# Experts' ends reordered, down bias moved into a combination by diagonal matmuls, two norms joined to it

## The edit

- Experts: the down bias and its loads, casts and matmuls are left out. In the first block the split x goes into the tile of the activations, so the second x is transposed before piece 4 and split after piece 6. In the last block the activations are split ahead of the last weight piece, and their transposition waits for `xf` only.
- Combination: the down bias of a tile is one product of the summed weights per expert with `b_down`; the four gathered tiles are added by matmuls with diagonal tiles of the weights. Row norm, second norm, its transposition and split follow in the same stage, row tile by row tile, and the ring of the projection's weights is begun in it.
- The stages `fn` and `n2` of the first layer fall away; the router's one-hot tile is kept until the combination.

```diff
 experts_stage
-                    biases((0, 1))
-                product(0, c, xT, c // 2, 2 + 2 * (c % 2))
-            pe.wait_ge(s["xg"], 32)
-            trans_x()
+                if c == 4:
+                    pe.wait_ge(s["xg"], 32)
+                    trans_x()
...
+                    biases()
+                product(0, c, aT, c // 2, 2 + 2 * (c % 2))
...
-                    if c == 19:
-                        biases((2,))
...
-            pe.wait_ge(s["xT"], last + 2)
+            pe.wait_ge(s["xf"], last + 2)
...
+            hi(0, 0)
-            x_out(1)
-            for c in range(11):
+            x_out(1, aT)
+            for c in range(1, 11):
                 hi(0, c)
...
+                if c == 6:
+                    act.wait_ge(s["xT"], 1)
+                    x_out(2, xT)
             sigmoid(1)
-            x_out(2)
...
+            a_out(last + 1)
             hi(last, 11)
-            act.wait_ge(s["brow"], last * 96 + 128)
-            nc.scalar.copy(bp[0:LO_ROW + 3, :], brow[:, :]).then_inc(s["bh"], 1)
-            a_out(last + 1)
...
+            a_lo(last + 1)
             lo(last, 11)
-            bias_lo(last + 2)
-            a_lo(last + 1)
 combine_stage, new: TensorE
+            pe.wait_ge(s["wf"], 1)
+            for t in range(NT):
+                last = nc.tensor.transpose(g.PS[0:NE, 7, t * P:(t + 1) * P], wf[:, t, :], g.ident[:, :])
...
+            for t in range(NT):
+                if t >= 2:
+                    pe.wait_ge(s["m"], t - 1)
+                for h in range(2):
+                    nc.tensor.matmul(sums(t)[:, h, :], wft[:, t * P:(t + 1) * P], bd[:, h * BANK:(h + 1) * BANK], start=True, stop=False)
+                for k in range(TOPK):
+                    n = t * TOPK + k
+                    pe.wait_ge(s["dg"], n + 1)
+                    pe.wait_ge(s["y"][n % R], 16 * (n // R + 1))
+                    for h in range(2):
+                        last = nc.tensor.matmul(sums(t)[:, h, :], dg[:, n, :], yg[:, n % R, h * BANK:(h + 1) * BANK], start=False, stop=k == TOPK - 1)
+                    last.then_inc(s["acc"], 1)
+                if t >= 2:
+                    pe.wait_ge(s["xn"], t - 1)
+                    for k in range(4):
+                        turn(t - 2, k)
...
+            pe.wait_ge(s["m"], NT)
+            for k in range(4, KD):
+                for t in range(NT):
+                    last = turn(t, k)
 combine_stage, new: ScalarE
+            for t in range(NT):
+                act.wait_ge(s["done"], t + 1)
+                root(0, t)
+                act.wait_ge(s["fin"], t + 1)
+                root(1, t)
+                act.wait_ge(s["rs2"], t + 1)
+                nc.scalar.mul(xn[:, t, :], g.x[:, t, :], rs[:, 1, t:t + 1]).then_inc(s["xn"], 1)
 combine_stage, new: VectorE
+            for n, (t, k) in enumerate(items):
+                nc.vector.tensor_scalar(dg[:, n, :], g.ident[:, :], r.wk[:, t, k:k + 1], None, ALU.mult).then_inc(s["dg"], 1)
+            dve.wait_ge(s["ldg"], 16)
+            for t in range(NT):
+                dve.wait_ge(s["acc"], TOPK * (t + 1))
+                nc.vector.tensor_tensor(acc[:, t % 2, :], sums(t).rearrange("p h n -> p (h n)"), gate[:, 1, :], ALU.mult).then_inc(s["m"], 1)
+                dve.wait_ge(s["m"], t + 1)
+                nc.vector.tensor_tensor(g.x[:, t, :], g.x[:, t, :], acc[:, t % 2, :], ALU.add).then_inc(s["done"], 1)
+                dve.wait_ge(s["rt1"], t + 1)
+                nc.vector.reciprocal(rs[:, 0, t:t + 1], rt[:, 0, t:t + 1]).then_inc(s["rs1"], 1)
+                dve.wait_ge(s["rs1"], t + 1)
+                nc.vector.scalar_tensor_tensor(out=g.x[:, t, :], in0=g.x[:, t, :], scalar=rs[:, 0, t:t + 1], in1=gr[:, :], op0=ALU.mult, op1=ALU.mult).then_inc(s["fin"], 1)
+                dve.wait_ge(s["rt2"], t + 1)
+                nc.vector.reciprocal(rs[:, 1, t:t + 1], rt[:, 1, t:t + 1]).then_inc(s["rs2"], 1)
 combine_stage, new: SyncE
+            sp.wait_ge(s["y"][(N - 5) % R], 16 * ((N - 5) // R + 1))
+            begin.begin(sp, g.ring)
```

More of the change, by code:

```diff
@@ L1607, in router_stage @@
         rc = st.sb("rc", [P, NT])
-        oh = st.sb("oh", [P, NT, TOPK, NE])
+        oh = r.oh
         mask = st.sb("mask", [P, NT, NE])
@@ L1778, in experts_stage @@
         aT = pair(st.sb, "aT", [P, KD, P])
-        brow = st.sb("brow", [LO_ROW + 3, D])
+        brow = st.sb("brow", [LO_ROW + 2, D])
         bp = st.sb("bp", [P, D], F32R)
-        sel = st.sb("sel", [P, 3, P], F32R)
+        sel = st.sb("sel", [P, 2, P], F32R)
         ga = st.sb("ga", [P, D])
@@ L1787, in experts_stage @@
         wg, wu, wd = (I[n][0].rearrange("e (p k) n -> e p k n", k=KD) for n in ("w_gate", "w_up", "w_down"))
-        bg, bu, bd = (I[n][0] for n in ("b_gate", "b_up", "b_down"))
+        bg, bu = (I[n][0] for n in ("b_gate", "b_up"))
         gate = g.PS[:, 2:4, :].rearrange("p b n -> p (b n)")
@@ L1819, in _ @@
                     sp.wait_ge(s["bz"], 1)
-                    for row, b in enumerate((bg, bu, bd)):
+                    for row, b in enumerate((bg, bu)):
                         bias(row, b, e0)
@@ L1830, in _ @@
                         bias(1, bu, en)
-                        bias(2, bd, ej)
                 for c in range(16, 20):
@@ L1836, in _ @@
                 piece(last, c, wd, el, c - 8)
-            sp.wait_ge(s["bl"], last + 1)
-            bias(2, bd, el)
         @blk.gpsimd
@@ L1881, in product, with biases @@
                 done.then_inc(s["used"], 1)
-            def biases(rows):
-                for row in rows:
+            def biases():
+                for row in range(2):
                     for h in range(2):
@@ L1924, in _ @@
             for c in range(8, 12):
-                if c == 11:
-                    pe.wait_ge(s["bl"], last + 2)
-                    biases((2,))
                 product(last, c, aT, c - 8, 6)
@@ L1940, in bias_hi, with x_out @@
             def bias_hi(n):
-                act.wait_ge(s["brow"], n * 96)
-                nc.scalar.copy(bp[0:LO_ROW + 3, :], brow[:, :]).then_inc(s["bh"], 1)
-            def x_out(n):
+                act.wait_ge(s["brow"], n * 64)
+                nc.scalar.copy(bp[0:LO_ROW + 2, :], brow[:, :]).then_inc(s["bh"], 1)
+            def x_out(n, to):
                 act.wait_ge(s["tx"], n)
@@ L1951, in x_out @@
                 act.wait_ge(s["xf"], n)
-                nc.scalar.copy(xT.hi[:, :, :], xf[:, :, :]).then_inc(s["xh"], 1)
+                nc.scalar.copy(to.hi[:, :, :], xf[:, :, :]).then_inc(s["xh"], 1)
             def a_out(n):
@@ L1994, in _ @@
                 hi(j, 20)
-                x_out(j + 3)
+                x_out(j + 3, xT)
                 hi(j, 21)
@@ L2016, in bias_lo, with x_lo @@
                 dve.wait_ge(s["bh"], n)
-                low = slice(LO_ROW, LO_ROW + 3)
+                low = slice(LO_ROW, LO_ROW + 2)
                 nc.vector.tensor_tensor(bp[low, :], brow[low, :], bp[low, :].bitcast(F32), ALU.subtract).then_inc(s["bl"], 1)
-            def x_lo(n):
+            def x_lo(n, to):
                 dve.wait_ge(s["xh"], n)
-                nc.vector.tensor_tensor(xT.lo[:, :, :], xf[:, :, :], xT.hi[:, :, :].bitcast(F32), ALU.subtract).then_inc(s["xT"], 1)
+                nc.vector.tensor_tensor(to.lo[:, :, :], xf[:, :, :], to.hi[:, :, :].bitcast(F32), ALU.subtract).then_inc(s["xT"], 1)
             def a_lo(n):
@@ L2042, in _ @@
             nc.vector.memset(brow[:, :], 0.0).then_inc(s["bz"], 1)
-            for row in range(3):
+            for row in range(2):
                 done = nc.vector.tensor_tensor(sel[:, row, :], g.ident[:, row:row + 1].to_broadcast([P, P]),
@@ L2046, in _ @@
             done.then_inc(s["sel"], 1)
-            x_lo(1)
-            for c in range(4):
+            lo(0, 0)
+            x_lo(1, aT)
+            for c in range(1, 4):
                 lo(0, c)
             bias_lo(1)
-            for c in range(4, 9):
+            for c in range(4, 7):
                 lo(0, c)
-            lo(0, 9)
-            lo(0, 10)
+            x_lo(2, xT)
+            for c in range(7, 11):
+                lo(0, c)
             clamp(8)
             activate(1)
-            x_lo(2)
             with dve.Fori(0, last) as j:
@@ L2072, in _, with combine_stage, sums, column @@
                 lo(j, 20)
-                x_lo(j + 3)
+                x_lo(j + 3, xT)
                 lo(j, 21)
                 lo(j, 22)
+            a_lo(last + 1)
             lo(last, 11)
-            bias_lo(last + 2)
-            a_lo(last + 1)
-def combine_stage(nc, g, r, ybuf):
-    R = 4
-    with Stage(nc, "cb", ["acc", "m", "done", "sq"], pool_dma=[("y", R)]) as st:
+def combine_stage(nc, g, I, r, ybuf, gate, gain, shift, dst, begin):
+    R, F, N = 8, 4, NT * TOPK
+    with Stage(nc, "cb", ["ldb", "ldg", "wp", "wf", "wt", "wft", "dg", "acc", "sum", "m", "done", "sq1", "rt1", "rs1", "fin", "sq2", "rt2", "rs2",
```

(115 more changed lines are left out.)

## The computation

```python
# 32 experts, 4 per token; clamp at 7, alpha 1.702
gate = min(h @ w_gate[e] + b_gate[e], 7);  up = clip(h @ w_up[e] + b_up[e], -7, 7)
y[e] = ((up + 1) * gate * sigmoid(1.702 * gate)) @ w_down[e] + b_down[e]
x = x + g2 * sum_k wk[t, k] * y[e(t, k)]         # wk: softmax over the 4 chosen
x = rmsnorm(x, final_norm_g)                      # end of the first block
h = rms_norm(x, g_attn) * (1 + sc_a) + sh_a       # beginning of the second
proj = h @ w_in_2[0]
```

## Baseline

| | |
|---|---|
| median of the timed runs | 4042.61 us |
| the profiled execution, its time / its span | 4046.57 us / 4044.7 us |
| granted TensorE clock, mean of the span | 0.938 |
| PE, DVE, ACT busy, share of the span | 90%, 67%, 48% |
| experts' stage, first to last weight product | about 1260 to 2505 us |
| there, 1890 to 2410 us: PE, DVE, ACT busy of 520 us | 520.0, 504.5, 434.4 |
| there: granted clock, DMA share, rate | 1.00, 0.98, 381 GB/s |
| two down-bias matmuls of a block (from 2406.95 us to the next start, 2407.40) | 0.45 us |
| first gather of the combination issued / last row sum added into x | 2510.3 / 2547.8 us |
| first matmul of the projection `pj` | 2579.8 us |
| 2520 to 2560 us: PE busy, granted clock | 0, 0.50 |

### Profiler output for the unedited kernel

One profiled execution on the slowest core, in us unless ns is written; L12 is line 12 of the kernel. 1 busy time (PEld: TensorE's weight loads), 2 busy tenths in 40 slices (PEclk: granted clock), 3 DMA queues, 4 the chain that ended last, 5 costly groups with the idle time before them and its releaser, 6 DMA issues. The chain is left out here.

```text
span 4044.7 us, 50446 instructions
## 1 busy us (share of the span) xinstructions
PE 3634.6 (90%) x18604; PEld 3058.6 (76%) x18604; DVE 2721.0 (67%) x3184; ACT 1961.3 (48%) x2544; POOL 467.5 (12%) x443
## 2 busy tenths in 40 slices
PE   4999999989986999999999996588799989778998
PEld 2779999967764888888888885467588767667876
DVE  4776666637446999999999997777555334753323
ACT  4533222222224888888888885237322232743222
POOL 0021111100000111011110011127000001720000
PEclk8989999999987999999999998789899999999999
DMA  4332000037426999999999996620255323012322
GB/s 163 107 136 114 1 1 0 0 116 258 153 102 232 362 384 386 379 378 379 378 386 383 379 378 237 240 58 32 88 182 177 123 67 82 32 42 84 99 89 68
DMA packets 263980, 733.53 MB, mean 181 GB/s; under 512 B 35151, under 2 KB 140303, under 8 KB 211351
## 3 DMA queue, kind: packets, MB, share of 16 engines
q1 hardware_dynamic: 250760, 681.43, 46.4%
q0 software_dynamic: 8192, 32.51, 2.4%
q10 hardware_dynamic: 4896, 17.83, 1.1%
HBM read 684.45 MB, written 52.76 MB: 182 GB/s over the span
## 5 line engine op out<-in xcount | busy, mean ns | idle before, releaser
L2013 DVE TENSOR_TENSOR ex_WP_lo<-ex_W,ex_WP_hi 128x2048 fp32r<-128x2048 f32 x408 | 919.0, 2286 | 45.0 <-ACT ex_WP_hi L1938 40.0
L1938 ACT CAST ex_WP_hi<-ex_W 128x2048 fp32r<-128x2048 f32 x408 | 766.3, 1910 | 181.4 <-PE PS L73 180.6
L71 PE MATMUL PS<-ex_WP_hi,ex_xT_hi 128*128 128x512 f32 x1088 | 428.9, 394 | 16.6 <-DVE ex_WP_lo L2013 8.3
L73 PE MATMUL PS<-ex_WP_hi,ex_xT_lo 128*128 128x512 f32 x1088 | 425.9, 391 | 0.0
L72 PE MATMUL PS<-ex_WP_lo,ex_xT_hi 128*128 128x512 f32 x1088 | 425.7, 391 | 0.0
L71 PE MATMUL PS<-lhT_hi,fu_WP_hi 128*128 128x512 f32 x704 | 280.9, 399 | 23.2 <-DVE fu_WP_lo L2677 23.2
L72 PE MATMUL PS<-lhT_lo,fu_WP_hi 128*128 128x512 f32 x704 | 278.8, 396 | 0.0
L73 PE MATMUL PS<-lhT_hi,fu_WP_lo 128*128 128x512 f32 x704 | 278.5, 396 | 0.0
L71 PEld LDWEIGHTS PS<-ex_WP_hi,ex_xT_hi 128*128 128x128 f32 x1088 | 205.6, 189 | 62.3 <-issue 17.2
L73 PEld LDWEIGHTS PS<-ex_WP_hi,ex_xT_lo 128*128 128x128 f32 x1088 | 205.4, 189 | 43.3
L72 PEld LDWEIGHTS PS<-ex_WP_lo,ex_xT_hi 128*128 128x128 f32 x1088 | 205.7, 189 | 40.8
(11 more groups left out here) (556 smaller groups left out, 8286.3 us busy)
## 6 DMA issues: line engine op xcount, KB each, us to landing
ex_W<-in_w_gate SPq DMA_DIRECT2D x136, 1024.0 KB, 7.4
ex_W<-in_w_up SPq DMA_DIRECT2D x136, 1024.0 KB, 7.7
ex_W<-in_w_down SPq DMA_DIRECT2D x136, 1024.0 KB, 7.9
ringb<-in_w_gu SPq DMA_DIRECT2D x88, 512.0 KB, 4.2
ringb<-in_w_mod SPq DMA_DIRECT2D x72, 512.0 KB, 5.1
ringa<-in_w_mod SPq DMA_DIRECT2D x56, 512.0 KB, 5.2
s_ybuf<-x_sb SPq DMA_DIRECT2D x1, 24576.0 KB, 64.8
ringb<-in_w_down SPq DMA_DIRECT2D x44, 512.0 KB, 3.5
```

Of the source, the lines that this page charges most:

```text
L71: nc.tensor.matmul(out, lhs.hi, rhs.hi, start=start, stop=False)
L73: return nc.tensor.matmul(out, lhs.lo, rhs.hi, start=False, stop=stop)
L1938: nc.scalar.copy(WP.hi[:, c % RP], W[:, c % RAW]).then_inc(s["hi"], 1)
L2013: nc.vector.tensor_tensor(WP.lo[:, c % RP], W[:, c % RAW], WP.hi[:, c % RP].bitcast(F32), ALU.subtract).then_inc(s["lo"][c % RP], 1)
```

## Expected

The prediction took VectorE's circle to bound the loop and TensorE the combination. Gains of 1 (loop), 9 (front), 5.5 (back) and 4 (combination) sum to 19.5 us, giving 4023 us, range 4011 to 4034.

## Timing with the edit

About level: a run takes 0.46% less time than it did.

The changed kernel takes 4025.75 us, median of five runs (4020.89 to 4028.12), against 4042.97 us of the kernel before in the same series: ratio 0.9954, 95% interval 0.9939 to 0.9968. It is faster by some 17 to 19 us (17.2 by the medians, 18.6 by the ratio). The profiled execution took 4028.12 us, its span 4026.3 us.

What follows compares the result with a forecast made beforehand.

Steps and rivals of the forecast that it cites:

- The loop: Experts' loop: of 15 us of TensorE's down-bias matmuls that look free, gain 1 us, 0.1 at most per block.
- this circle of VectorE's: Experts' loop: VectorE works gapless from one wait to x's low half, setting the 35.9 us period, which the change does not shorten.
- the wait of 0.86 us: Experts' loop: VectorE's one wait per block, said to end with TensorE's first piece of the block.
- The front: Before the experts' loop: it waits only for the clamp, starting near 1287 instead of 1295; 8 us, perhaps 1 of clock.
- The 1 us hoped for from the clock: Start of the experts' loop: perhaps 1 us of clock on top of the 8 us from the earlier start.
- The back: After the last expert block: activations before the last piece's cast, no bias cast between, 4.2 us; bias matmuls and clock 1.3.
- The 1.3 us for bias matmuls and clock: End of the experts: 1.3 us gained from bias matmuls and clock, beside 4.2 us from the activations' order.
- The combination: Last gathers to first projection: TensorE replaces VectorE as limit, sums end near 2551, later; what follows is shorter; gain 4 us.
- The forty f32 products: Combination: 32 matmuls for sixteen gathers and 8 for the bias, about 0.87 us each, 35 us on TensorE.
- The 2 us forecast for the ring's loads: Combination: the earlier ring loads share the queues with the last gathers and cost about 2 us.
- the sum of 19.5 us: Whole kernel: gains of 1 + 9 + 5.5 + 4 us, with 4023 us predicted.
- The way to the slower side: Combination: TensorE stays at half clock waiting for gathers, 35 us become 70, kernel ends at 4057; slower had chance 0.04.

## Looking back

### Why the prediction came out as it did

The forecast was 4023 us with a range of 4011 to 4034; the measured median is 4025.75. The gain of 17 to 19 us comes, first, from the experts' two ends: reordered alone, in the kernel before, they gave 10.3 us (4032.28 against 4042.57). With the ends in their old order the changed kernel still gained 7.0 us (4035.57). By its profile 5.3 of them lie in the combination with the two norms joined to it, 0.9 behind the last block's x, where a cast of bias rows is gone, and 0.7 in the loop. The loop of 33 blocks gave 0.8 us in the changed kernel, though 15 us of TensorE's work left it, and 0.7 of it came too where the ends were reordered and the down bias stayed.

**The loop, forecast 1 us: the size was right, the mechanism was not.** The forecast said that VectorE works without a gap from one wait to x's low half, and that this circle of VectorE's sets the period. (A circle is a chain of work and waits that comes back to its own start one block later.) That step failed. When 1.25 us per block of VectorE's work (the low half of two bias rows) were left out, the time stayed at 4026.97 us, and a wait of 1.3 us for ScalarE's cast of piece 18 appeared in its place. In the kernel before and in the changed kernel this wait is there too, but at 0.13 to 0.14 us it is too short to be printed: three low halves there take 6.92 us in one row, against 6.70 where nothing is waited for. The circle is this: 21.2 us after the loop's start TensorE has freed the buffer that piece 18 goes into; ScalarE casts it (1.9 us); VectorE has piece 18, the clamp, piece 19, the activation, piece 20 and x to do (12.5 us); TensorE starts 0.2 us later. The sum is 35.8 to 35.9 us. The down-bias matmuls stand ahead of piece 19 on TensorE, behind the stretch that the circle takes in, so they are in none of its terms. With 1.25 us taken out of the activation, inside the circle, the period fell from 35.87 to 35.67 us; with as much taken out beside it, it did not move. It fell no further because a second circle, through VectorE and ScalarE, takes 35.65 us in that trace.

TensorE's own work with the down bias was a limit of the same size: with the activation cut in the kernel before, where the down bias is in place, TensorE works from block to block without a pause, the period is 35.87 us and the time 4044.11 us, no gain. With the down-bias matmuls left out of the kernel before, the time was 4042.69 us against 4042.57, and a gap of 0.6 us opened at TensorE's loop start. Either one taken away alone leaves the other.

The other end of the forecast's circle was misread as well. The profile puts the wait of 0.86 us ahead of piece 11 down to TensorE by way of ScalarE's cast, and the forecast took it for TensorE's first piece of the block. But this cast starts 1.0 us after ScalarE's own copies of the result, in the kernel before (2377.19 us) and also with the activation cut in the changed kernel (2396.80 us), where TensorE's first piece had been done 1.2 us earlier.

The Trainium skill, "Perfetto Trace Analysis", section "Identifying the Most-Contended Engine", says to optimize first the engine with the highest occupancy, and for TensorE not to judge by its matmul busy share. The second half agrees with this case: TensorE was shown as busy for 520.0 of 520 us, and two matmuls less per block bought nothing. The first half does not: VectorE was busy for 504 of these 520 us, TensorE's weight loads for 433, and 1.25 us per block less on VectorE bought nothing either, as long as they came from outside the circle.

**The front, forecast 9 us, measured 6.2.** The first product started 18.9 us after the router's last cast instead of 22.2, 3.4 us earlier where 2.8 were forecast. But the forecast had the clamp begin as soon as TensorE was done with the first block (1282.5 us). VectorE was then at the low half of piece 9 and had that of piece 10 still to make: x's split had been put among them, ScalarE had waited 1.7 us for the transposition ahead of it, and the clamp began at 1285.4, 2.9 us after TensorE's end. TensorE idled 5.4 us where the forecast's numbers leave 3. The 1 us hoped for from the clock did not come: after 5.4 us of idling TensorE ran at half clock (0.43 us from matmul to matmul) for 4.4 us again, against 5.0 us after 8.3 before.

**The back, forecast 5.5 us, measured 4.2.** The order of the activations gave the forecast 4.2, in the kernel with the ends reordered alone as well. The 1.3 us for bias matmuls and clock gave nothing: from the first matmul of the last product to the copy of its result it is 13.34 us against 13.23, with two matmuls less, because the matmuls ran at half clock for 4.4 us after 4.7 us of idling, against 3.2 us after 8.6 before. So less idling bought no clock here.

**The combination, forecast 4 us, measured 5.6: near the size through errors that offset each other.** TensorE did replace VectorE as the limit: it is busy for 41.5 of the 44 us from the first gather on, and without the eight bias products the way to the norm's first output column is 5.4 us shorter. The forecast put the last row sum at 2551 us, 3 us later than before; from the first gather to it it is 45.0 us against 37.5, 7.5 us more. Most of this is the bias products' 5.4: without them it is 39.6 us. The forty f32 products took 39.4 us instead of 35, some 3 us of it because the first eight records ran at half clock. From the last row sum to the norm's first column it is 6.5 us, where the forecast had 10 and the kernel before 19.6: one row tile's two norms in place of four, two barriers and the wait for the gain row fewer stand in these 13.1 us, and no run parts them. The 2 us forecast for the ring's loads among the last gathers did not show: TensorE waits for no gather there.

So the sum of 19.5 us came close to the 17 to 19 measured with the front and the back sized 4 us too high, the combination 1.6 too low, and the loop's 1 us right for another reason than the one given.

**The way to the slower side**, half clock throughout the combination, did not happen. The granted clock was 0.50 up to 2507.4 us and full from there to the last gathered product (0.97 from 2505 to 2541). The bias products, which started while the first gather was under way, were not needed for this: without them the clock rose 3.9 us after the first gathered product.

### What to carry to other kernels

An engine that is busy all the time need not be what sets a loop's period. Before work is taken from it, follow one period from start to start, through every buffer that has to be freed and every engine's order, and ask whether the work stands inside that circle. A wait too short to be printed can hide in a merged row, so compare such a row with one of as many operations that waits for nothing. Taking one of two equal limits away gives nothing; it takes both. And a second circle can stand close behind: the cut that shortened this one by 1.25 us was paid with 0.2. At the ends of a loop, where each engine waits for the one before it, the order alone was worth more (10 us) than all that was taken out of the loop.

### What was not expected of the hardware

A plain f32 matmul of 512 columns appears as two records of 0.43 us from start to start, 0.86 us together at full clock, and takes 1.9 us at half (two bias products are shown with 1.98 and 3.78 us), whether 32 or 128 rows are multiplied; in fp32r the matmul takes 0.23. Adding four gathered tiles by such matmuls (7.1 us a row tile) is therefore slower than VectorE's four passes over them in the kernel before:

```profile
2524.22 0.76 DVE L2114 TENSOR_SCALAR cb_acc<-cb_yg,r_wk 128x1024 f32<-128x1024 f32 x1
2525.08 4.06 DVE L2117 SCALAR_TENSOR_TENSOR cb_acc<-cb_yg,r_wk,cb_acc 128x1024 f32<-128x1024 f32 x3
```

That is 4.9 us. That the matmuls pay through what they let VectorE and ScalarE do meanwhile is an argument: no run adds the tiles on VectorE with the two norms joined.

After a pause of TensorE between 4.3 and 8.7 us at the two ends, ten traces show 3.2 to 5.4 us more at half clock (granted clock 0.50) once it had resumed, and a longer pause did not mean a longer stretch: 3.2 us after 8.6 us in the kernel before, 5.4 us after 4.5 us with the activation behind x.
